# Latent attention on one core: the four sequences of a group taken in turn inside each key piece and each value page, with six units of keys held instead of four

## Chip, cores and metric

The kernel is one program on one core of a Trainium2 chip. Its metric is the time of one execution in device microseconds. Engines are named as in the profile: PE multiplies matrices (PEld is its weight load), DVE, ACT and POOL work on rows, SP only issues transfers. Transfers (DMA) that SP, ACT and POOL issue run on the core's 16 DMA engines.

## The reference, cut to what matters

One step of a two-layer decoder. Layer 0 has, beside a linear recurrence, an attention over latent keys. For the 512 prompt rows it is causal attention with 8 heads; for 8 sampled sequences of 4 new rows each it is attention over 4096 past rows, held in pages of 128 rows that a table points to, and over the 4 new rows. This change touches only the part for the 8 sequences:

```python
def one(args):
    pt, ql, qp, cn, kn = args
    cp = ckv_pool[pt].reshape(-1, KV_LORA)
    kp = kpe_pool[pt].reshape(-1, QK_ROPE)
    s_past = (jnp.einsum('qhc,kc->hqk', ql, cp) + jnp.einsum('qhr,kr->hqk', qp, kp)).astype(jnp.float32) * SM_SCALE
    s_new = (jnp.einsum('qhc,kc->hqk', ql, cn) + jnp.einsum('qhr,kr->hqk', qp, kn)).astype(jnp.float32) * SM_SCALE
    s_new = jnp.where(causal, s_new, -jnp.inf)
    p = jax.nn.softmax(jnp.concatenate([s_past, s_new], -1), axis=-1).astype(cp.dtype)
    n_past = cp.shape[0]
    return (jnp.einsum('hqk,kc->qhc', p[..., :n_past], cp)
            + jnp.einsum('hqk,kc->qhc', p[..., n_past:], cn))
```

A latent row has 256 numbers and a rotary key of 32; together they are 288, which the kernel holds turned, as three pieces of 96 rows (`keysT`). Everything is float32.

## The kernel before

The attention is one stage, `mla_layer`, between two barriers of all engines. It handles the sample tile first, then four tiles `t` of 128 prompt rows. Each prompt tile has a **prelude** (norms, projections, turns, and the output product of a tile that is two places behind, whose weights `w_out` come in parts of 1024 KB through ACT's queue) and then a **loop** over the 8 heads. Into that loop `steps_after` writes four **steps** of the sampled sequences, so that there are 16 steps in all, 8 for each of two groups of four sequences (`GB` = 4).

A step takes four pages (512 past rows) of each of the four sequences of its group. On PE it has three places, with work of the heads between them:

- `scores` (line 1280; **S** below): for each sequence `b` the product of its 32 queries with four pages of keys, as three accumulating products over the pieces `k`. Each writes 32 x 512 numbers; sequence `b` has rows 32b to 32b+31 of bank 6. A wait for the keys of `b` stands ahead of its three products.
- `turn_probs` (line 1291): four turns of the exponentials.
- `values` (line 1313; **V** below): for each sequence four accumulating products of 32 x 256 over its pages, into rows 32b to 32b+31 of bank 0, with a wait for its values ahead.

Between S and the turns, DVE takes a maximum (line 1576) and ACT the exponentials (line 1451). DVE's `add` (line 1592) follows V.

What one sequence needs in one step is a **unit**: four pages, so 4 x 144 KB of keys and 4 x 128 KB of values. There are 64 units. SP loads the key units in order into a ring of `KRING` = 4 buffers (`load_keys`, line 1221): unit n is issued when the scores of unit n-4 are done (semaphore `ps`, which S raises once for each sequence). POOL loads the value units into a ring of `RING` = 6 (`load_values`, line 1204) in the same way, by semaphore `gv`, which V raises once for each sequence. Ahead of its four or six first units a queue waits for nothing in the loop.

Two large buffers have other uses. `x` holds the rows of the residual, five tiles, and SP loads it whole early in the stage; DVE first touches tile `t` of it in the prelude two places later (`add_out`). `proj` holds the projections, read for the last time when the norms of the fourth prompt tile are done, inside the third loop.

Of the kernel before, what the change touches and what calls it, by code (L numbers as in the profile page):

```python
# [1094 lines left out]
def mla_layer(nc, base, A, proj, mixed_a, x, O):  # L1095
# [8 lines left out]
    RING, KRING = 6, 4  # L1104
    OC = 256
    ORDER = [SAMP] + list(range(SAMP))
    with Stage(nc, "mla") as st:
# [29 lines left out]
        keys = sb("keys", [QH, KRING, JP, 3, PAGE])  # L1137
# [67 lines left out]

        w_out_dram = A["w_out_e"].rearrange("(k p) n -> p k n", p=P)
# [7 lines left out]
        with nc.Block() as block:  # L1214
            @block.sync
            def _(sp):
                def load_keys(n):
                    if n >= KRING:
                        sp.wait_ge(ps, n - KRING + 1)
                    for i, page in enumerate(four_pages(mybir.EngineType.SP, n)):  # L1220
                        sp.dma_start(keys[:, n % KRING, i, :, :].rearrange("p a b -> p (a b)"),
                                     A["keysT"][bass.ds(page, 1), :, :].rearrange("a p x -> p (a x)")).then_inc(kin[n % KRING], 16)
# [12 lines left out]
                for dst, src in ((x[:, :, :], A["x0"].rearrange("(t p) d -> p t d", p=P)), (gain[:, :], A["ln1_g0"].partition_broadcast(P)),  # L1235
                                 (shift[:, :], A["ln1_b0"].partition_broadcast(P))):
                    sp.dma_start(dst, src).then_inc(x_in, 16)
                for n in range(KRING, UNITS):
                    load_keys(n)
# [22 lines left out]
            def _(pe):  # L1262
                mmul, turn = nc.tensor.matmul, nc.tensor.transpose

                def scores(u):

                    g, j = u // STEPS, u % STEPS - 1
                    for b in range(GB):
                        s = GB * g + b
                        cols = slice(s * ROWS, (s + 1) * ROWS)  # L1270
                        if j < 0:
                            for k in range(3):
                                mm = mmul(bank[b * ROWS:(b + 1) * ROWS, 6, 0:SEG], qlT[:, k, cols], knT[:, k, s * SEG:(s + 1) * SEG],
                                          start=k == 0, stop=k == 2)
# [19 lines left out]
                def values(u):  # L1294
# [5 lines left out]
                    if j < 0:  # L1300
                        pe.wait_ge(new_in, 16 * (g + 1))
                    for b in range(GB):
                        o = bank[b * ROWS:(b + 1) * ROWS, 0, 0:KV]
                        cols = slice(b * ROWS, (b + 1) * ROWS)
                        if j < 0:
# [1876 lines left out]
```

## Time and profile before

| what | value |
|---|---|
| median of 3 runs | 4314.55 us (4309.15 to 4316.36) |
| the profiled execution | 4321.03 us, its span 4318.8 us |
| PE busy | 3806.8 us, 88% of the span |
| DVE, ACT, POOL busy | 64%, 23%, 36% |
| DMA | 1168.40 MB, mean 271 GB/s |
| mean granted clock of PE | 0.933 of full speed |

The profiled execution is 6.5 us longer than the median; 2.2 us of it lie outside the span. The attention stage is a seventh or so of the span; no row of the page's list of costliest groups belongs to it above the fifteenth. A busy PE says little in this stage, since several products overlap there; what ends a wait says more.

### The profile page before, as it was taken

Reading aid. Unit: us, or ns where it says so; the run is one execution under the profiler, and the core shown is the slowest. Engines: PE = TensorE matmul, PEld = TensorE weight load, DVE = VectorE, ACT = ScalarE, POOL = GpSimd, SP = SyncE. Lnnn points to the kernel's source line nnn. Section 1 sums busy time; section 2 is a strip of 40 time slices with the busy share of each in tenths; the row PEclk is TensorE's granted clock in tenths of the full one; section 3 lists DMA queues with packets and bytes.
Section 4 is the critical chain, followed back from the end, with each engine's and each line's share of the span. In section 5 each row is a group of like instructions: output and inputs, shape, how many; then the busy total and the mean of one; then the engine's idle time right before and its main releaser. Section 6 shows DMA issues by size and latency. Waiting matters only on the chain. (4 is left out here: it accounts for less than half of the span.)

```text
span 4318.8 us, 50665 instructions
## 1 busy us (share of the span) xinstructions
PE 3806.8 (88%) x17166; PEld 2825.2 (65%) x17166; DVE 2763.9 (64%) x6184; ACT 1006.7 (23%) x2810; POOL 1551.9 (36%) x1332
## 2 busy tenths in 40 slices
PE   9798958888899989989898789968999899898986
PEld 4477844454777767767676544546777677676765
DVE  0155532222599988887776713355999888877767
ACT  0132201121122245431010012211222555310100
POOL 0021213332035365565554300000263665655543
PEclk9898879898999999989999899978999999899998
DMA  3100057775569799999999675413697999999996
GB/s 131 43 16 17 28 162 188 205 209 162 196 235 345 296 388 417 416 410 376 396 395 397 253 269 174 161 59 140 238 350 295 389 417 416 404 388 395 402 392 250
DMA packets 374218, 1168.40 MB, mean 271 GB/s; under 512 B 36914, under 2 KB 163523, under 8 KB 345994
## 3 DMA queue, kind: packets, MB, share of 16 engines
q0 software_dynamic: 159920, 570.80, 34.5%
q1 hardware_dynamic: 187386, 518.08, 32.9%
q10 hardware_dynamic: 26656, 76.29, 4.6%
q8 instruction: 138, 2.26, 0.2%
q14 instruction: 118, 0.97, 0.1%
HBM read 1091.93 MB, written 68.59 MB: 269 GB/s over the span
## 5 line engine op out<-in xcount | busy, mean ns | idle before, releaser
L2046 POOL DMA_INDIRECT peer_ru<-in_u_rows,peer_expert x512 | 803.0, 1568 | 1659.0 <-DVE peer_dot L2355 812.9
L2124 PE MATMUL peer_bank<-peer_xT,peer_u 128*128 128x288 f32 x4096 | 1029.4, 409 | 1.6 <-ACT peer_held L2251 1.6
L2124 PEld LDWEIGHTS peer_bank<-peer_xT,peer_u 128*128 128x128 f32 x4096 | 774.4, 192 | 205.4 <-issue 3.3
L2345 DVE SCALAR_TENSOR_TENSOR y<-peer_rv,peer_weight,y 128x1024 f32<-128x1024 f32 x512 | 656.7, 1283 | 80.2 <-issue 50.4
L2355 DVE CUSTOM_DVE_ANT_0 peer_ru<-peer_ru,x 128x1024 f32<-128x1024 f32 x512 | 623.4, 1218 | 39.4 <-DMA peer_ru<-in_u_rows,peer_expert 39.2
L2054 POOL DMA_INDIRECT peer_rv<-in_v_rows,peer_expert x512 | 538.0, 1051 | 229.4 <-issue 145.1
L2175 PE MATMUL peer_bank<-peer_u,region 128*128 128x288 f32 x1664 | 428.1, 421 | 62.4 <-DMA region<-in_v 62.4
L2175 PEld LDWEIGHTS peer_bank<-peer_u,region 128*128 128x128 f32 x1664 | 327.9, 198 | 160.0 <-DMA region<-in_v 67.1
L2175 PE MATMUL peer_bank<-region,peer_u 128*128 128x288 f32 x1536 | 376.4, 406 | 0.0
L2197 ACT ACTIVATE peer_act_g<-peer_dot 128x1 f32<-128x1 f32 x512 | 103.5, 202 | 1151.8 <-DVE peer_dot L2355 1142.8
L2494 DVE TENSOR_TENSOR peer_hidden<-peer_hidden,peer_bank 128x288 f32<-128x288 f32 x496 | 221.0, 451 | 225.9 <-PE peer_bank L2175 224.4
L2175 PEld LDWEIGHTS peer_bank<-region,peer_u 128*128 128x128 f32 x1536 | 292.3, 190 | 80.2
L2145 PE MATMUL peer_bank<-region 128*128 128x128 f32 x1152 | 172.4, 298 | 83.5 <-DVE region L2438 83.2
L2660 PE MATMUL mlstm_bank<-mlstm_w_in,mlstm_xT 128*128 128x448 f32 (+1 forms) x560 | 222.6, 554 | 22.5 <-DMA mlstm_w_in<-in_w_in_o 22.4
L1204 POOL DMA_DIRECT2D mla_vals<-in_cache_ckv x256 | 139.9, 546 | 279.8 <-PE mla_bank L1313 195.5
L2145 PEld LDWEIGHTS peer_bank<-region 128*128 128x128 f32 x1152 | 160.8, 208 | 112.6 <-DVE region L2438 84.6
L2660 PEld LDWEIGHTS mlstm_bank<-mlstm_w_in,mlstm_xT 128*128 128x128 f32 x560 | 108.4, 198 | 124.0 <-issue 107.1
L2255 ACT ACTIVATE peer_hidden<-peer_bank 128x288 f32<-128x288 f32 x200 | 82.0, 410 | 422.7 <-PE peer_bank L2124 422.7
L351 PE MATMUL rwkv_bank<-rwkv_solve 128*128 128x512 f32 (+2 forms) x480 | 172.3, 521 | 7.3 <-DMA rwkv_solve<-in_w_in_e 7.3
L2199 ACT ACTIVATE peer_weight<-peer_act_g,peer_gate 128x1 f32<-128x1 f32 x512 | 150.8, 295 | 16.6
L351 PEld LDWEIGHTS rwkv_bank<-rwkv_solve 128*128 128x128 f32 x480 | 88.7, 195 | 89.5 <-issue 77.1
L1280 PE MATMUL mla_bank<-mla_keys,mla_qlT 96*32 96x512 f32 x384 | 123.4, 618 | 19.8 <-DMA mla_keys<-in_keysT 19.7
(519 smaller groups left out, 4917.6 us busy)
## 6 DMA issues: line engine op xcount, KB each, us to landing
peer_u<-in_uT SPq DMA_DIRECT2D x128, 1024.0 KB, 9.1
peer_u<-in_v SPq DMA_DIRECT2D x32, 2048.0 KB, 12.6
region<-in_v SPq DMA_DIRECT2D x32, 2048.0 KB, 14.0
mlstm_w_in<-in_w_in_o SPq DMA_DIRECT2D x30, 1792.0 KB, 7.3
mla_keys<-in_keysT SPq DMA_DIRECT2D x256, 144.0 KB, 5.2
mla_vals<-in_cache_ckv POOLq DMA_DIRECT2D x256, 128.0 KB, 5.1
peer_held<-in_wq SPq DMA_DIRECT2D x16, 2048.0 KB, 8.2
scratch_early<-peer_hidden ACTq DMA_DIRECT2D x50, 576.0 KB, 9.7
```

The source lines that it names most:

```text
L351: mm = mmul(bank[:, in_bank(i), 0:m], xT[:, k, t * P:(t + 1) * P], w_in_ring[:, n % 2, k, 0:m], start=k == 0, stop=k == KD - 1)
L1204: eng.dma_start(vals[:, n % RING, i, :], A["cache_ckv"][bass.ds(page, 1), :, :].rearrange("a p x -> p (a x)")).then_inc(vin[n % RING], 16)
L2046: pool.indirect_dma_start(ru[:, n % U_ROWS, :], None, u_rows, bass.IndirectOffsetOnAxis(ap=expert[:, T, k:k + 1], axis=0)).then_inc(ru_in[ ...
L2054: pool.indirect_dma_start(rv[:, n % V_ROWS, :], None, v_rows, bass.IndirectOffsetOnAxis(ap=expert[:, T, k:k + 1], axis=0)).then_inc(rv_in[ ...
L2124: mm = mmul(bank[:, UNIT_BANKS[i], 0:TD], u[:, h % URING, i % 2, k, :], xT[:, k, :], start=k == 0, stop=k == KD - 1)
L2145: mm = mmul(bank[:, b % 4, i * NK:(i + 1) * NK], rowhot[:, b % 4, i, :], colhot[:, b % 4, i, :], start=True, stop=True)
L2175: mm = mmul(bank[:, SUM_BANKS[m % 6], 0:TD], v[g % 2][:, j, c * P:(c + 1) * P], part_w, start=j == 0, stop=j == GI - 1)
L2199: a_(weight[:, n:n + 1], act_g[:, n:n + 1], ACT.Identity, scale=gate[:, T, k:k + 1]).then_inc(weight_ok, 1)
L2345: V.scalar_tensor_tensor(out=y[:, T, :], in0=rv[:, n % V_ROWS, :], scalar=weight[:, n:n + 1], in1=y[:, T, :], op0=ALU.mult, op1=ALU.add).t ...
L2355: V.tensor_tensor_reduce(r, r, x[:, T, :], 1.0, 0.0, ALU.mult, ALU.add, dot[:, n:n + 1]).then_inc(dot_ok, 1)
L2494: tt(yT[:, c, :], yT[:, c, :], bank[:, SUM_BANKS[m % 6], 0:TD], ALU.add).then_inc(added, 1)
L2660: mm = mmul(o[:, 0:m], xT[:, k, t * P:(t + 1) * P], w[:, n % 2, k, 0:m], start=k == 0, stop=k == KD - 1)
```

## The change

In S the loops over `k` and `b` change places: the waits for all four sequences' keys come first, then for each piece one product of each sequence. In V likewise: the waits for all four sequences' values, then for each page one product of each sequence. The number and the shapes of the products stay the same. `ps` and `gv` are still raised once for each sequence, but now all four at the end of S and of V.

The ring of keys has six buffers, two of which are not memory of their own: they lie in `x`, tiles 2 to 4 (first 96 of its 128 rows), and from unit 48 on in `proj`. So `x` is loaded in two transfers: tiles 0 and 1 early, tiles 2 to 4 after the scores of unit 47, ahead of unit 50 on SP's queue. DVE waits for the second one in the prelude of the last prompt tile.

```diff
-    RING, KRING = 6, 4
+    RING, KRING = 6, 6
+    OWN, LATE = 4, 3 * 4 * GB
...
-        keys = sb("keys", [QH, KRING, JP, 3, PAGE])
+        keys = sb("keys", [QH, OWN, JP, 3, PAGE])
...
+        x_rows, proj_rows = (a[0:QH].rearrange("p a b -> p (a b)") for a in (x[:, 2:TILES, :], proj[:, :, :]))
+        UNIT = JP * 3 * PAGE
+
+        def key_unit(n):
+
+            i = n % KRING
+            if i < OWN:
+                return keys[:, i, :, :, :]
+            home = x_rows if n < LATE else proj_rows
+            return home[:, (i - OWN) * UNIT:(i - OWN + 1) * UNIT].rearrange("p (i k x) -> p i k x", i=JP, k=3)
+
...
                     if n >= KRING:
                         sp.wait_ge(ps, n - KRING + 1)
+                    if n >= LATE and n % KRING >= OWN:
+                        sp.wait_ge(norm, TILES)
...
-                for dst, src in ((x[:, :, :], A["x0"].rearrange("(t p) d -> p t d", p=P)), (gain[:, :], A["ln1_g0"].partition_broadcast(P)),
+                x0 = A["x0"].rearrange("(t p) d -> p t d", p=P)
+                for dst, src in ((x[:, 0:2, :], x0[:, 0:2, :]), (gain[:, :], A["ln1_g0"].partition_broadcast(P)),
                                  (shift[:, :], A["ln1_b0"].partition_broadcast(P))):
                     sp.dma_start(dst, src).then_inc(x_in, 16)
                 for n in range(KRING, UNITS):
+                    if n == LATE + 2:
+                        sp.wait_ge(ps, LATE)
+                        sp.dma_start(x[:, 2:TILES, :], x0[:, 2:TILES, :]).then_inc(x_in, 16)
                     load_keys(n)
...
-                    for b in range(GB):
-                        s = GB * g + b
-                        cols = slice(s * ROWS, (s + 1) * ROWS)
-                        if j < 0:
-                            for k in range(3):
...
-                        else:
-                            n = (g * JB + j) * GB + b
-                            pe.wait_ge(kin[n % KRING], 16 * JP * (n // KRING + 1))
-                            o = bank[b * ROWS:(b + 1) * ROWS, 6, :].rearrange("p (i x) -> p i x", i=JP)
-                            for k in range(3):
-                                mm = mmul(o, qlT[:, k, cols], keys[:, n % KRING, :, k, :], start=k == 0, stop=k == 2)
-                            mm.then_inc(ps, 1)
+                    unit = lambda b: (g * JB + j) * GB + b
+                    if j >= 0:
+                        for b in range(GB):
+                            pe.wait_ge(kin[unit(b) % KRING], 16 * JP * (unit(b) // KRING + 1))
+                    for k in range(3):
+                        for b in range(GB):
+                            s = GB * g + b
+                            cols = slice(s * ROWS, (s + 1) * ROWS)
...
+                                o = bank[b * ROWS:(b + 1) * ROWS, 6, :].rearrange("p (i x) -> p i x", i=JP)
+                                mm = mmul(o, qlT[:, k, cols], key_unit(unit(b))[:, :, k, :], start=k == 0, stop=k == 2)
+                                if k == 2:
+                                    mm.then_inc(ps, 1)
...
-                            for i in range(JP):
-                                mm = mmul(o, ppT[:, i, cols], vals[:, n % RING, i, :], start=i == 0, stop=i == JP - 1)
-                            mm.then_inc(gv, 1)
+                        pe.wait_ge(vin[unit(b) % RING], 16 * JP * (unit(b) // RING + 1))
+                    for i in range(JP):
+                        for b in range(GB):
+                            mm = mmul(out(b), ppT[:, i, cols(b)], vals[:, unit(b) % RING, i, :], start=i == 0, stop=i == JP - 1)
+                            if i == JP - 1:
+                                mm.then_inc(gv, 1)
...
                         if past == 0:
                             dve.wait_ge(x_in, 48)
+                        if past == 2:
+                            dve.wait_ge(x_in, 64)
```

The order of PE's instructions in the second step of the first prompt tile, before (a row gives line, result and operands, shape and count; `mla_keys` is the ring of keys, `mla_vals` that of values, `mla_KT`, `mla_prob` and `mla_Vs` are the heads, `mla_pp` the exponentials of the step):

```order
L1280 MATMUL mla_bank<-mla_keys,mla_qlT 32x512 x12
L1411 MATMUL mla_bank<-mla_KT,mla_qT 128x128
L1418 MATMUL mla_bank<-const_base,mla_prob 128x128
L1424 MATMUL mla_bank<-mla_Vs,mla_probT 128x64
L1291 MATMUL mla_bank<-const_base,mla_pp 128x128 x4
L1411 MATMUL mla_bank<-mla_KT,mla_qT 128x128
L1418 MATMUL mla_bank<-const_base,mla_prob 128x128
L1424 MATMUL mla_bank<-mla_Vs,mla_probT 128x64
L1313 MATMUL mla_bank<-mla_vals,mla_ppT 32x256 x16
```

And the same place after the change, where two of this step's four units lie in `x`:

```order
L1299 MATMUL mla_bank<-x,mla_qlT 32x512 x2
L1299 MATMUL mla_bank<-mla_keys,mla_qlT 32x512 x2
L1299 MATMUL mla_bank<-x,mla_qlT 32x512 x2
L1299 MATMUL mla_bank<-mla_keys,mla_qlT 32x512 x2
L1299 MATMUL mla_bank<-x,mla_qlT 32x512 x2
L1299 MATMUL mla_bank<-mla_keys,mla_qlT 32x512 x2
L1433 MATMUL mla_bank<-mla_KT,mla_qT 128x128
L1440 MATMUL mla_bank<-const_base,mla_prob 128x128
L1446 MATMUL mla_bank<-mla_Vs,mla_probT 128x64
L1311 MATMUL mla_bank<-const_base,mla_pp 128x128 x4
```

Still twelve products of scores; the first six rows show three rounds, one for each piece, each over four sequences. Nothing else on PE has moved.

SP's queue after the initial transfers, before, where `x` comes whole once four units of keys are issued:

```order
L1234 DMA mla_wuk<-in_w_uk_e 128x2x512
L1234 DMA mla_wuv<-in_w_uv_e 128x2x512
L1237 DMA x<-in_x 128x5x1024
L1237 DMA mla_gain<-in_ln_g 128x1024
L1237 DMA mla_shift<-in_ln_b 128x1024
L1197 TENSOR_LOAD mla_pages
```

SP's queue after the change between units 49 and 50, in the prelude of the last prompt tile, where the larger part of `x` comes now:

```order
L1235 DMA mla_keys<-in_keysT 96x384
L1235 ISA
L1235 DMA mla_keys<-in_keysT 96x384
L1256 DMA x<-in_x 128x3x1024
L1198 TENSOR_LOAD mla_pages
L1198 ISA x8
L1235 ISA
L1235 DMA mla_keys<-in_keysT 96x384
```

Three fifths of the transfer of `x` have moved behind 44 more units of keys, and one transfer is added to SP's queue. Early in the stage two more units of keys stand ahead of `wuk`, `wuv` and `x`.

## Rows read from the trace of the kernel before

**Rows 1.** Busy time by stretch: the attention stage.
```profile
core 0: us, PE busy (x) PEld busy (x) DVE busy (x) ACT busy (x) POOL busy (x), PEclk, DMA share, GB/s
587.00:1112.00 525.00, 421.14 (x2064) 246.35 (x2064) 145.27 (x419) 95.91 (x237) 141.56 (x259) 0.87 0.70 196
```
**Rows 2.** Busy time by stretch: the four loops, and the prelude before the fourth.
```profile
658.90:728.00 69.10, 59.44 (x276) 24.95 (x275) 15.38 (x56) 13.09 (x41) 26.99 (x50) 0.90 0.89 221
...
759.90:831.50 71.60, 61.78 (x299) 27.34 (x298) 20.12 (x66) 15.82 (x43) 26.78 (x49) 0.90 0.84 237
...
873.10:941.60 68.50, 60.96 (x323) 29.56 (x321) 20.98 (x66) 17.63 (x43) 25.91 (x48) 0.95 0.85 235
941.60:974.60 33.00, 28.78 (x142) 21.96 (x142) 10.06 (x22) 4.73 (x10) 9.06 (x17) 1.00 0.66 191
974.60:1051.30 76.70, 68.36 (x346) 33.21 (x344) 16.79 (x47) 19.03 (x42) 21.85 (x40) 0.89 0.70 189
```
**Rows 3.** Timeline of PE, loop of prompt tile 2: start, us, instructions [idle before].
```profile
873.18 5.43 PE L1280 MATMUL mla_bank<-mla_keys,mla_qlT 96*32 96x512 f32 x24
...
883.83 3.95 PE L1313 MATMUL mla_bank<-mla_vals,mla_ppT 128*32 128x256 f32 x29
887.40 0.62 PE L1280 MATMUL mla_bank<-mla_keys,mla_qlT 96*32 96x512 f32 x1
...
894.19 2.76 PE L1280 MATMUL mla_bank<-mla_keys,mla_qlT 96*32 96x512 f32 x6 [1.69 <-DMA mla_keys<-in_keysT]
...
901.30 3.95 PE L1313 MATMUL mla_bank<-mla_vals,mla_ppT 128*32 128x256 f32 x29
```
**Rows 4.** Timeline of PE, loop of prompt tile 3, one step at half clock.
```profile
995.86 5.33 PE L1280 MATMUL mla_bank<-mla_keys,mla_qlT 96*32 96x512 f32 x6 [2.76 <-DMA mla_keys<-in_keysT]
```
**Rows 5.** Line L1280 alone in the first and last S of the first loop.
```profile
658.90:664.40 5.50, 5.43 (x24) 1.50 (x24) 1.00 0.02 7
...
707.00:718.30 11.30, 9.18 (x24) 2.05 (x24) 1.00 1.07 254
```
**Rows 6.** Line L1313 alone in the third V of the first loop.
```profile
703.40:708.10 4.70, 4.59 (x32) 2.39 (x32) 1.00 1.07 242
```
**Rows 7.** Products of the new rows' values: timeline, then the clock of that stretch.
```profile
836.48 1.08 PE L1306 MATMUL mla_bank<-mla_vnew,mla_ppT 16*32 16x256 f32 x8 [0.34 <-ACT mla_ppT L1458]
...
836.30:838.00 1.70, 1.08 (x8) 0.20 (x8) 0.31 (x1) 0.12 (x1) 1.17 (x3) 0.50 0.82 194
```
**Rows 8.** One record's duration (ns min/median/max), lines L1306 and L1313.
```profile
L1306 PE MATMUL mla_bank<-mla_vnew,mla_ppT x16: 628/630/632, 637.7 to 836.9; 16*32 16x256 f32 x16
...
L1313 PE MATMUL mla_bank<-mla_vals,mla_ppT x512: 378/379/637, 668.7 to 1050.9; 128*32 128x256 f32 x171
```
**Rows 9.** SP's queue: first four key units, then the first loop's keys.
```profile
592.40 12.76 SPq L1221 DMA_DIRECT2D mla_keys<-in_keysT  x16
...
663.24 61.62 SPq L1221 DMA_DIRECT2D mla_keys<-in_keysT  x64
```
**Rows 10.** Page, DMA issues: KB each, median us from issue to landing.
```profile
mla_keys<-in_keysT SPq DMA_DIRECT2D x256, 144.0 KB, 5.2
mla_vals<-in_cache_ckv POOLq DMA_DIRECT2D x256, 128.0 KB, 5.1
```
**Rows 11.** Timeline of POOL: the first unit of values in a loop.
```profile
674.30 1.72 POOL L1204 DMA_DIRECT2D mla_vals<-in_cache_ckv  x3 [34.69 <-PE mla_bank L1313]
```
**Rows 12.** Busy time by stretch: 10 us each in the first loop.
```profile
680.00:690.00 10.00, 8.54 (x44) 4.83 (x43) 3.67 (x13) 5.09 (x12) 4.63 (x9) 0.83 1.00 259
...
700.00:710.00 10.00, 8.30 (x56) 4.38 (x55) 4.56 (x21) 2.67 (x10) 5.17 (x10) 1.00 1.07 242
```
**Rows 13.** Between S and V, second and third step of the fourth loop.
```profile
1001.20:1009.70 8.50, 8.50 (x33) 6.15 (x33) 3.11 (x10) 5.33 (x10) 1.13 (x3) 0.56 1.08 302
1018.70:1023.50 4.80, 4.80 (x32) 3.74 (x32) 3.16 (x9) 3.43 (x8) 2.48 (x5) 1.00 0.92 266
```
**Rows 14.** PE's waits in the last prelude: us in total, times, longest.
```profile
PE mla_bank L1342 <- DMA mla_w_out<-in_w_out_e: 1.2, 1, 1.2
```

More of the change, by code:

```diff
@@ L1219, in load_keys @@
                         sp.wait_ge(ps, n - KRING + 1)
+                    if n >= LATE and n % KRING >= OWN:
+                        sp.wait_ge(norm, TILES)
                     for i, page in enumerate(four_pages(mybir.EngineType.SP, n)):
-                        sp.dma_start(keys[:, n % KRING, i, :, :].rearrange("p a b -> p (a b)"),
+                        sp.dma_start(key_unit(n)[:, i, :, :].rearrange("p a b -> p (a b)"),
                                      A["keysT"][bass.ds(page, 1), :, :].rearrange("a p x -> p (a x)")).then_inc(kin[n % KRING], 16)
@@ L1267, in scores @@
                     g, j = u // STEPS, u % STEPS - 1
[L1268 to L1272 removed]
+                    unit = lambda b: (g * JB + j) * GB + b
[6 more added lines that the diff above has]
+                            cols = slice(s * ROWS, (s + 1) * ROWS)
+                            if j < 0:
                                 mm = mmul(bank[b * ROWS:(b + 1) * ROWS, 6, 0:SEG], qlT[:, k, cols], knT[:, k, s * SEG:(s + 1) * SEG],
                                           start=k == 0, stop=k == 2)
[L1275 to L1281 removed]
+                            else:
+                                o = bank[b * ROWS:(b + 1) * ROWS, 6, :].rearrange("p (i x) -> p i x", i=JP)
+                                mm = mmul(o, qlT[:, k, cols], key_unit(unit(b))[:, :, k, :], start=k == 0, stop=k == 2)
+                                if k == 2:
+                                    mm.then_inc(ps, 1)
                     if j < 0:
@@ L1301, in values @@
                         pe.wait_ge(new_in, 16 * (g + 1))
-                    for b in range(GB):
-                        o = bank[b * ROWS:(b + 1) * ROWS, 0, 0:KV]
-                        cols = slice(b * ROWS, (b + 1) * ROWS)
-                        if j < 0:
-                            mm = mmul(o, ppT[0:SEG, 0, cols], vnew[:, b, :], start=True, stop=True)
-                            if b == GB - 1:
-                                mm.then_inc(s_pv, 1)
-                        else:
-                            n = (g * JB + j) * GB + b
-                            pe.wait_ge(vin[n % RING], 16 * JP * (n // RING + 1))
-                            for i in range(JP):
-                                mm = mmul(o, ppT[:, i, cols], vals[:, n % RING, i, :], start=i == 0, stop=i == JP - 1)
-                            mm.then_inc(gv, 1)
+                    out = lambda b: bank[b * ROWS:(b + 1) * ROWS, 0, 0:KV]
+                    cols = lambda b: slice(b * ROWS, (b + 1) * ROWS)
+                    if j < 0:
+                        for b in range(GB):
+                            mm = mmul(out(b), ppT[0:SEG, 0, cols(b)], vnew[:, b, :], start=True, stop=True)
+                        mm.then_inc(s_pv, 1)
+                        return
+                    unit = lambda b: (g * JB + j) * GB + b
+                    for b in range(GB):
+                        pe.wait_ge(vin[unit(b) % RING], 16 * JP * (unit(b) // RING + 1))
+                    for i in range(JP):
+                        for b in range(GB):
+                            mm = mmul(out(b), ppT[:, i, cols(b)], vals[:, unit(b) % RING, i, :], start=i == 0, stop=i == JP - 1)
+                            if i == JP - 1:
+                                mm.then_inc(gv, 1)
                 def group_end(g):
```

## Prediction

> **What bounds it now.** I read the busy time by stretch first. The attention stage takes 525 us [rows 1]; everything outside it stays as it is, since barriers close it off. Inside it the four loops take 69.1, 71.6, 68.5 and 76.7 us, 285.9 in all, 17.9 a step [rows 2]. Next the timeline of PE in one loop [rows 3]: an S whose keys are all there takes 5.43 us, a V 4.59 [rows 6]; S and V overlap by about 1 us where a V is followed by the next S (V starts at 883.83, S at 887.40). From the end of S to V it is 4.4 us here (896.95 to 901.30), and 4.8 in the fourth loop at full clock [rows 13]. So a step that waits for nothing takes about 5.4 + 4.4 + 3.6 = 13.4 us; the 4.5 us above that are waits for keys. The last S of the first loop took 11.3 us for the same 24 records [rows 5].
>
> Two things make keys late, and the views show both. SP gets to a unit only when one of four buffers is free, and needs (12.76 - 1.9) / 3 = 3.6 us for each [rows 9]; and the DMA engines are full: shares of 1.00 to 1.08 at 242 to 259 GB/s in the first loop [rows 12]. The reader should see that PE is busy and yet not the bound in the later steps of a loop.
>
> **What the change does to S and V.** Six records of one sequence alone take 2.76 us [rows 3], and 5.33 at half clock [rows 4]. If four sequences run side by side, S takes about that instead of 5.43. Do they? The products of the new rows' values already stand in the new order, four sequences next to each other. Their eight records took 1.08 us at half clock, and one of them 0.63 [rows 7, 8]: two rounds of four, the second 0.45 behind the first. So four do run together, with 16 rows of contraction; at 96 and 128 rows no row here shows four. Today's 24 records in 5.43 us are already faster than the 4 x 2.76 of a file, so sequences do overlap there. I take four. V is then eight rounds: at full clock 7 x 0.22 + 0.38 = 1.9 us, at half clock 7 x 0.45 + 0.63 = 3.8. PE's own chain thus loses 2.7 us in S and 2.7 in V, 5.4 a step, 86 us over 16 steps at most.
>
> **What the six key units and the later release do.** Keys set the pace, so the loop must be counted by their cycle. Before, S released buffers one by one; now all four come free at its end. But two of the next step's four units are there already, and only two stand between S and the next S. From a release to SP's first transfer it is about 1.6 us (the first sequence is done near 661.7, the transfer goes out at 663.24, [rows 9]); the second unit follows 3.6 us later, its last transfer 1.5 after that, and 5.2 us pass to landing [rows 10]. S to S: 2.8 + 1.6 + 3.6 + 1.5 + 5.2 = 14.7 us at full clock, 17.3 with S at half clock. Values have the same shape, with six buffers as before: POOL's first transfer of the first loop, at 674.30 [rows 11], is 15.4 us after S began, some 2 us behind V's first sequence (5.4 + 4.4 + 3.6).
>
> A loop is three cycles, S, the way to V, and V. At full clock: 44.1 + 2.8 + 4.4 + 1.9 = 53 us. At half clock: 51.9 + 5.3 + about 7 (8.5 in the fourth loop [rows 13], less in the first, which has smaller heads) + 3.8 = 68 us.
>
> Bytes give a second bound. A unit is 0.59 MB of keys and 0.52 of values [rows 10]. Once a loop runs, 10 units of each are still to come (12 and 10 before): 11.1 MB. Keys flow from 4.3 us after its start, alone until values join near 11 us (2.8 + 4.4 + 1.9 + 2), at 0.59 MB in 3.6 us; the other 10 MB at 255 GB/s take 39 us. The last keys land near 50 us, then S, way and V: 58. The same count on the loops of before (values join at 15.4 us, 12.3 MB) gives 57 + 2.7 + 4 + 4.6 = 68, and 69.1 was measured, so I trust it to a few us. Hence 58 at full clock rather than 53.
>
> **The clock.** It is granted 0.89 to 0.95 in the loops [rows 2], where PE is 86 to 89% busy. After the change S and V are 4.7 us of some 15, the wait ahead of S is one piece of 3 to 6 us, and no longer filled with single sequences' products. Where PE stood still in the rows, the clock fell: S with 2.76 us of waiting is followed by a stretch at 0.56 in which the same way to V took 8.5 us instead of 4.8 [rows 4, 13]. I take loops halfway between the bounds, (58 + 68) / 2 = 63 us, against 71.5 now: 8.5 x 4 = 34 us gained.
>
> The Trainium skill (TensorE: Matmul & The Clock Gate, "HAM oscillation — how this bites in real kernels") speaks against more: bursts of matmuls shorter than the DMA waits between them run throttled each time. By it every S and V would be at half clock, the loops 68 us and the gain 14. The rows agree that waits bring the clock down, not that it stays down.
>
> **Small terms.** The second transfer of `x`, 1.5 MB, 6 us at 255 GB/s, goes out in the fourth prelude ahead of the last 14 key units. That prelude has 33 us with a DMA share of 0.66 [rows 2], so 11 us of room; the units behind it are needed only at the loop. DVE's `add_out` needs `x` half-way through, some 20 us after its issue. PE's wait for `w_out` there is 1.2 us [rows 14] and may grow by 0 to 6; I take 2. Early in the stage two more key units (7 us of SP) stand ahead of `wuk` and `wuv`, which go out some 7 us after 605 [rows 9] and are first used in the first prompt tile's prelude, well before 658.9: nothing, hidden by the norms and projections of the sample tile; if that cover were gone it would cost those 7 us. SP's new waits cost nothing: unit 50 needs unit 44's scores, which now come at the same moment as unit 47's, and the norms are done inside the third loop. Preludes that begin at half clock more often: 0 to 8 us, I take 2. Instructions: the same number on PE.
>
> **Sum.** 34 - 2 - 2 = 30 us. The profiled execution took 4321.0; 4291 would follow. The median lies 6.5 lower: 4314.6 - 30 = 4285 us, 0.7% faster.
>
> **Rivals.**
> - *DMA keeps up.* If landings stay at 5.2 us and the clock holds, loops take 53 to 58 us: 54 to 74 gained, 4 lost again, 4245 to 4265. For it: over whole loops the DMA share is 0.70 to 0.89 [rows 2]. Against: rows 12 and the waits above.
> - *Half clock throughout.* Loops at 68: 14 - 4 = 10 gained, 4305.
> - *Not side by side.* If 96 and 128 rows of contraction don't run four at a time, S and V stay near 5.4 and 4.6 and only the two key units help: 1.2 MB less in each loop, 4.6 us, of which the late release takes back 2 to 3 (S starts only when all four are there). 6 to 10 us gained at most: 4304 to 4315, no change.
> - *Slower: the late release.* SP now sits idle until S ends, then all transfers of the step come in a burst next to POOL's. If that burst lands in 8 us instead of 5.2 and S is at half clock, the cycle is 20.1 us and the loop 60.3 + 16.1 = 76: 20 lost, with the small terms 24, 4338. It decides from a cycle of 18.1 us, landings of 6.0 at half clock. For it: shares over 1. Against: four units of each kind in 18.1 us are 245 GB/s, which the engines give today [rows 12].
>
> **Chances.** The forecast (gain of 12 to 54) 0.65; DMA keeps up 0.12; half clock throughout 0.08, half of it inside 0.2%; not side by side 0.07; slower 0.08, a third of it inside 0.2%. A measurement here tells 0.2%, 8.6 us, from no change. Faster 0.82, same 0.12, slower 0.06. With 8 in 10: from the full-clock loops with a little more, 4254, to the half-clock ones, 4306.
>
> **What would show it.** S of 2.8 us at full clock with all four records of a round starting together; V of 1.9; S to S of 15 to 17 us; the DMA share in loops above 0.9; the granted clock of the loops at 0.7 to 0.8; four loops of 250 us in all. It would be wrong if S still takes 5 us at full clock, if the cycle stays near 18, or if preludes grow by more than a few us.

## The result and the profile after

Twelve runs each, side by side: before 4321.09 us (4309.15 to 4334.53), after 4299.91 (4294.85 to 4311.30). The ratio is 0.9949, 95% interval 0.9936 to 0.9962: 22 us less (16 to 28), where 30 were forecast and 4285 us. Faster, inside the range, and smaller than predicted.

Busy time by stretch, columns as in [rows 1]: the stage up to 1085 us, the four loops, and the prelude before the fourth.

```profile
587.00:1085.00 498.00, 335.62 (x2064) 213.26 (x2064) 144.91 (x419) 95.31 (x236) 141.72 (x259) 0.79 0.74 206
...
658.90:719.70 60.80, 39.11 (x276) 17.55 (x276) 15.55 (x57) 13.10 (x41) 26.26 (x48) 0.72 0.91 227
751.90:818.20 66.30, 40.41 (x299) 19.35 (x298) 20.00 (x66) 15.84 (x43) 26.23 (x48) 0.74 0.85 239
858.30:923.30 65.00, 41.23 (x322) 21.50 (x321) 20.94 (x65) 17.65 (x43) 26.33 (x48) 0.76 0.91 248
962.40:1025.10 62.70, 43.19 (x346) 22.48 (x344) 16.48 (x46) 18.95 (x42) 21.85 (x40) 0.84 0.75 213
...
923.30:962.40 39.10, 31.14 (x142) 23.60 (x142) 10.13 (x22) 4.73 (x10) 8.74 (x16) 0.91 0.74 200
```

Against [rows 2] the loops went from 285.9 us to 254.8 (31.1 less), and the fourth prelude from 33.0 to 39.1. From the first S to the last V it is 366.2 us instead of 392.4. This stretch is the measure below. PE's busy time in a loop fell from 59 to 68 us to 39 to 43, and its granted clock from 0.89 to 0.95 down to 0.72 to 0.84: PE, busy for 163.9 us of 254.8, now stands still for a third of a loop.

Timeline of PE in the loop of prompt tile 2, the places of [rows 3]; then the clock of the first V and the third S.

```profile
866.41 1.93 PE L1334 MATMUL mla_bank<-mla_vals,mla_ppT 128*32 128x256 f32 x32
870.14 2.78 PE L1299 MATMUL mla_bank<-mla_keys,mla_qlT 96*32 96x512 f32 x24 [1.80 <-DMA mla_keys<-in_keysT]
...
883.24 3.64 PE L1334 MATMUL mla_bank<-mla_vals,mla_ppT 128*32 128x256 f32 x32 [5.82 <-DMA mla_vals<-in_cache_ckv]
893.49 1.07 PE L1299 MATMUL mla_bank<-x,mla_qlT 96*32 96x512 f32 x2 [6.61 <-DMA mla_keys<-in_keysT]
...
913.09 1.07 PE L1299 MATMUL mla_bank<-mla_keys,mla_qlT 96*32 96x512 f32 x2 [6.59 <-DMA x<-in_keysT]
```
```profile
866.40:868.40 2.00, 1.95 (x33) 0.94 (x32) 0.32 (x3) 1.04 (x3) 0.00 (x0) 1.00 0.64 186
893.40:898.90 5.50, 5.41 (x25) 1.26 (x25) 0.00 (x0) 0.00 (x0) 3.74 (x7) 0.50 1.09 282
```

S takes 2.78 us for its 24 records at full clock, 2.4 GHz (5.43 before) and V 1.93 (4.59). At half clock, 1.2 GHz, they take 5.35 (893.49 to 898.84) and 3.64. The longest waits are on keys, 6.6 us ahead of the third S and of the fourth; the second V waits 5.8 us for its values. S to S is 11.8, 23.4 and 19.6 us in this loop.

In the second loop the third S waited longest. PE's longest waits there (total, times, longest), then the DMA answer for 20 us of it (count, KB each, median us to landing), and the share of the DMA engines in 10 of them:

```profile
PE mla_bank L1299 <- DMA mla_keys<-in_keysT: 16.3, 2, 12.4
```
```profile
DMA packets 4329, 6.46 MB, mean 307 GB/s; under 512 B 547, under 2 KB 3708, under 8 KB 4328
...
q0 software_dynamic: 932, 2.54, 39.7%
q1 hardware_dynamic: 1527, 2.01, 33.4%
q10 hardware_dynamic: 1869, 1.90, 31.6%
...
mla_w_out<-in_w_out_e ACTq DMA_DIRECT2D x2, 1024.0 KB, 20.5
mla_keys<-in_keysT SPq DMA_DIRECT2D x8, 144.0 KB, 10.0
x<-in_keysT SPq DMA_DIRECT2D x8, 144.0 KB, 13.9
```
```profile
782.00:792.00 10.00, 1.91 (x12) 0.68 (x16) 0.00 (x0) 0.00 (x0) 4.88 (x10) 0.50 1.06 319
```

Here the next tile's two parts of `w_out` (2 MB) travel beside this step's keys. The engines are full, three queues take 32 to 40% each, and a key transfer lands after 10 to 14 us, where the median of the whole kernel before is 5.2 [rows 10]. The change didn't bring this about: in the kernel before, the keys that travelled beside the same two parts (778 to 802 us) took as long.

```profile
mla_keys<-in_keysT SPq DMA_DIRECT2D x24, 144.0 KB, 10.1
```

The Trainium skill (DMA: Bandwidth & Descriptors, "Queues, rings and completion order") says that each DMA engine takes turns, packet by packet, between the queues that have work. Shares of about a third fit that; the turns themselves show in no row here, and the packets of the three queues (932, 1527 and 1869) are not equally many.

Starts of the first three S in the first loop (of the second and third S the first two records), SP's queue there, and the fourth prelude (PE's wait, then the products):

```profile
659.10 2.78 PE L1299 MATMUL mla_bank<-mla_keys,mla_qlT 96*32 96x512 f32 x24
...
671.16 1.07 PE L1299 MATMUL mla_bank<-x,mla_qlT 96*32 96x512 f32 x2 [3.04 <-DMA mla_keys<-in_keysT]
...
689.49 1.07 PE L1299 MATMUL mla_bank<-mla_keys,mla_qlT 96*32 96x512 f32 x2 [4.76 <-DMA x<-in_keysT]
```
```profile
663.41 12.36 SPq L1235 DMA_DIRECT2D mla_keys<-in_keysT  x16
678.00 5.20 SPq L1235 DMA_DIRECT2D x<-in_keysT  x8
```
```profile
PE mla_bank L1364 <- DMA mla_w_out<-in_w_out_e: 4.8, 1, 4.8
```
```profile
936.56 7.07 PE L1364 MATMUL mla_bank<-mla_w_out,mla_mT 128*128 128x256 f32 x32
...
949.30 9.51 PE L1364 MATMUL mla_bank<-mla_w_out,mla_mT 128*128 128x256 f32 x32 [4.80 <-DMA mla_w_out<-in_w_out_e]
```

SP's first transfer goes out 1.5 us after S's end (661.88), as forecast, and SP needs 3.5 us for a unit: (12.36 - 1.9) / 3, where 1.9 is for the four transfers of the last unit. The wait for `w_out` grew from 1.2 us [rows 14] to 4.8, and the 32 products behind it take 9.51 us instead of 7.07.

### The profile page after: what moved, and what is told of

The parts are those of the page before. It is cut to its first block and busy times, and to the rows that moved or that the text cites. A ratio compares the mean times of both kernels' runs of the same rounds, so it can differ in the third digit from the quotient of the medians.

```text
span 4297.6 us, 50735 instructions
## 1 busy us (share of the span) xinstructions
PE 3721.8 (87%) x17166; PEld 2789.0 (65%) x17166; DVE 2763.9 (64%) x6184; ACT 1007.7 (23%) x2810; POOL 1550.5 (36%) x1332
## 3 DMA queue, kind: packets, MB, share of 16 engines
q1 hardware_dynamic: 187402, 518.08, 33.2%
## 5 line engine op out<-in xcount | busy, mean ns | idle before, releaser
L2115 PE MATMUL peer_bank<-peer_xT,peer_held 128*128 128x288 f32 x512 | 135.4, 419 | 0.0
## 6 DMA issues: line engine op xcount, KB each, us to landing
peer_u<-in_v SPq DMA_DIRECT2D x32, 2048.0 KB, 12.7
region<-in_v SPq DMA_DIRECT2D x32, 2048.0 KB, 13.7
```

Source lines behind the costliest of these rows:

```text
L2115: mm = mmul(bank[:, c % 2, 0:m], wq[:, i % 2, k, c % 4 * P:(c % 4 + 1) * P], cols[:, k, :], start=k == 0, stop=k == KD - 1)
```

## The experiments

All timed runs in one table. "Stretch" is first S to last V; the loops are read from windows as above. Each kernel's ratio is to the kernel before, run beside it on the same chip.

| kernel | ratio to before (95%) | loops, us | sum | fourth prelude | stretch |
|---|---|---|---|---|---|
| before | 1 | 69.1, 71.6, 68.5, 76.7 | 285.9 | 33.0 | 392.4 |
| the change | 0.9949 (0.9936 to 0.9962) | 60.8, 66.3, 65.0, 62.7 | 254.8 | 39.1 | 366.2 |
| ring only | 0.9934 (0.9911 to 0.9957) | 65.7, 66.2, 64.5, 66.8 | 263.1 | 35.8 | 370.7 |
| order only | 1.0115 (1.0095 to 1.0135) | 80.2, 86.5, 83.9, 82.9 | 333.5 | 32.9 | 437.6 |
| new S only | 0.9960 (0.9946 to 0.9975) | 62.5, 66.5, 66.4, 64.6 | 260.1 | 35.9 | 367.6 |
| new V only | 0.9965 (0.9950 to 0.9981) | 63.5, 69.2, 69.1, 64.1 | 265.8 | 35.4 | 373.2 |
| filled waits | 0.9940 (0.9919 to 0.9962) | 59.6, 67.2, 66.2, 61.9 | 254.8 | 33.9 | 359.5 |
| `x` later | 0.9937 (0.9918 to 0.9956) | 63.0, 66.5, 66.0, 63.0 | 258.5 | 33.2 | 362.5 |
| half of values | 0.9908 (0.9882 to 0.9933) | 58.7, 63.8, 63.9, 63.1 | 249.5 | 32.8 | 353.5 |
| fixed pages | 0.9907 (0.9890 to 0.9925) | 56.4, 63.2, 59.8, 59.6 | 239.0 | 34.4 | 345.9 |
| numbers early | 0.9936 (0.9920 to 0.9953) | 56.7, 60.3, 60.9, 63.5 | 241.4 | 33.6 | 347.2 |
| numbers early, half of values | 0.9832 (0.9810 to 0.9853) | 52.9, 55.8, 55.7, 54.3 | 218.6 | 32.9 | 323.1 |
| numbers early, `x` later, old order | 0.9953 (0.9937 to 0.9969) | 59.1, 70.9, 69.5, 67.0 | 266.5 | 32.8 | 372.5 |
| numbers early, `x` later | 0.9900 (0.9880 to 0.9921) | 59.5, 60.4, 62.1, 62.8 | 244.8 | 32.9 | 350.0 |

**The two halves of the change.** Ring only keeps the six key units and puts S and V back as they were; order only keeps the new S and V with four key units and `x` loaded whole.

```diff
 # order only
-    RING, KRING = 6, 6
+    RING, KRING = 6, 4
 # ring only: in S (and in the same way in V)
-                    for k in range(3):
-                        for b in range(GB):
+                    for b in range(GB):
+                            pe.wait_ge(kin[n % KRING], 16 * JP * (n // KRING + 1))
+                            for k in range(3):
```

> Six key units as in the change, but S and V in their old order, sequence by sequence. Theory A (the loop's pace is the cycle from a release of key buffers to the landing of the units that the next step lacks; the order shortens S and V inside it, the ring cuts the units it waits for from four to two): S of 5.4 us, V of 4.6, but two units are there early and the others are released one by one, so S seldom waits; a step nears the 13.4 us of a step without waits, held back by bytes: loops of 60 to 66 us, 250 in all, and the time within 0.2% of the change itself, 4295 to 4310. Rival B (PE's shorter chain is what pays, the ring only makes room): loops of 69 to 71 us, the time within 0.2% of the kernel before. Rival C (the bytes pay, 1.2 MB less in each loop): loops 4.6 us shorter, 267 us in all, 4300 to 4305.

> The new order of S and V, but four key buffers and x loaded whole, as before. Theory A: now all four key units of the next step are issued only after S has ended: S to S is 2.8 + 1.6 + 3 x 3.6 + 1.5 + 5.2 = 22 us at full clock, 24.5 at half: loops of 75 to 84 us against 71.5, the time 14 to 50 us above the kernel before, 4330 to 4370. Rival B (PE's shorter chain pays): loops of 58 to 65 us as in the change, 4295 to 4305.

Windows of the loops, ring only and then order only:

```profile
650.78:716.46 65.68, 56.07 (x276) 23.85 (x275) 15.43 (x56) 13.04 (x41) 26.88 (x50) 0.84 0.86 227
748.40:814.55 66.15, 56.93 (x299) 26.29 (x298) 20.06 (x66) 15.82 (x43) 26.78 (x49) 0.92 0.89 249
854.48:918.96 64.48, 58.69 (x322) 29.72 (x321) 20.91 (x65) 17.63 (x43) 26.23 (x48) 0.92 0.89 256
954.71:1021.50 66.79, 63.01 (x345) 32.55 (x344) 16.69 (x45) 19.14 (x42) 21.85 (x40) 0.90 0.69 200
sum 263.10, PE 234.70 PEld 112.41 DVE 73.08 ACT 65.63 POOL 101.74; mean PE 58.67 PEld 28.10 DVE 18.27 ACT 16.41 POOL 25.44
```
```profile
642.10:722.30 80.20, 39.22 (x276) 16.95 (x275) 15.36 (x56) 13.05 (x41) 26.22 (x48) 0.66 0.62 177
...
sum 333.47, PE 174.47 PEld 86.49 DVE 72.73 ACT 65.81 POOL 100.52; mean PE 43.62 PEld 21.62 DVE 18.18 ACT 16.45 POOL 25.13
```

Order only makes PE cheaper by 76 us (174.5 us busy in the loops, 250.5 before) and the loops 48 us longer than before, at a DMA share of 0.62 in the first: with four buffers, released together, neither PE nor the DMA engines are full, and each step waits for four units issued after the S before it. That is the price of the late release, together with S's wait for all four units at its start; no run has one without the other. The ring alone gives what the whole change gives: in the loops the change is 8.3 us better, in the stretch 4.5, and the two ratios overlap. So the ring pays; without it the new order costs 50 us.

Rival C for the ring, fewer bytes in a loop, is too small. Length times GB/s of the windows gives 62.8 MB in the four loops before and 61.2 with the ring only; 1.6 MB are 6 us at 255 GB/s, and the loops lost 22.8. What went is waiting for keys inside S: the 16 S, waits included, take 143 us before and 119 with the ring only (87 would be 16 S without a wait). Theory A had the loops at 250 us, too good by 13.

**One new half of the order each**, both with the ring. The edits are those above, for V and for S.

> Six key units and the new order in S alone; V goes sequence by sequence. Theory A: V of 4.6 us instead of 1.9 to 3.6, but its value buffers come free one by one, from its start on, so values are asked for about as early; it fills PE's wait and keeps the clock up: loops of 60 to 66 us, within 0.2% of the change. Rival B: V's 2.7 us are lost in every step, 43 us: as slow as the kernel before or slower, 4320.

> Six key units and the new order in V alone; S goes sequence by sequence and releases key buffers one by one, from 2.6 us after its start. Theory A: the keys' cycle is no longer than in the change, since the first release comes as early as the change's; S at full clock 5.4 us: loops of 60 to 66 us, within 0.2% of the change. Rival B: S's 2.7 us are lost in every step, 4320.

Sums of the loops, new S only and then new V only:

```profile
sum 260.08, PE 195.47 PEld 102.72 DVE 72.75 ACT 65.21 POOL 100.83; mean PE 48.87 PEld 25.68 DVE 18.19 ACT 16.30 POOL 25.21
```
```profile
sum 265.77, PE 197.54 PEld 93.47 DVE 72.92 ACT 65.22 POOL 100.69; mean PE 49.39 PEld 23.37 DVE 18.23 ACT 16.30 POOL 25.17
```

Each takes about 38 us off PE's busy time and within 3 us nothing off the loops; both together, in the change, take 71 us and 8.3. So PE is hardly what the loops wait for once the ring is there.

**The clock.** Unused products of 128x512 fill PE's waits ahead of S, none, two, five and five in the four steps of a loop.

```diff
+                        for _ in range((0, 2, 5, 5)[j % 4]):
+                            mmul(bank[:, 6, :], C["ident"], wuv[:, 0, :], start=True, stop=True)
```

> The change, with products that nothing uses on PE just ahead of each S that waits for keys (two ahead of a loop's second S, five ahead of the third and fourth, each 128 x 512 by 128 rows into bank 6, which S overwrites). They keep PE busy while it waits. Theory A (in the change S runs at half clock because PE stood still ahead of it, and S is part of the keys' cycle): S of 2.8 us at full clock in the later steps, 2.5 us less in each cycle, 10 to 20 us less in all than the change. Rival D (the bytes pace the loop, the clock costs nothing there): S is shorter and the wait ahead of it longer by as much; the time of the change within 0.2%, or longer by what filling delays S.

The third step of the second loop with the filling (five unused products are ten records), then its S; then the sum of the loops:

```profile
785.79 5.40 PE L1289 MATMUL mla_bank<-mla_wuv,const_base 128*128 128x512 f32 x10
792.67 2.78 PE L1301 MATMUL mla_bank<-mla_keys,mla_qlT 96*32 96x512 f32 x24 [1.48 <-DMA mla_keys<-in_keysT]
```
```profile
sum 254.80, PE 195.81 PEld 97.12 DVE 72.92 ACT 65.41 POOL 100.69; mean PE 48.95 PEld 24.28 DVE 18.23 ACT 16.35 POOL 25.17
```

S ran in 2.78 us in 14 of 16 steps (4 of 16 in the change), and the loops take the same 254.8 us. The time from the second S to the fourth, summed over the four loops, is 161 us with the filling and 159 without: a quicker S only lengthened the wait behind it. That the clock as a whole costs nothing isn't shown: V ran at full clock in 6 steps with the filling and in 11 without, so slower V may hide a gain.

**The second transfer of `x`**, cut in two: tile 2 where it was, tiles 3 and 4 behind the last key units.

```diff
-                        sp.dma_start(x[:, 2:TILES, :], x0[:, 2:TILES, :]).then_inc(x_in, 16)
+                        sp.dma_start(x[:, 2:3, :], x0[:, 2:3, :]).then_inc(x_in, 16)
...
+                sp.dma_start(x[:, 3:TILES, :], x0[:, 3:TILES, :]).then_inc(x_in, 16)
```

> The change, but the second transfer of x brings only tile 2 (0.5 MB) in the fourth prelude; tiles 3 and 4 follow behind the last key units. Theory A: the fourth prelude grew by 6 us because 1.5 MB of x stood ahead of parts of w_out (PE's wait 4.8 us instead of 1.2, and half clock after it); 1 MB less takes 3 to 6 us off, the prelude near 34 us. Rival E (the prelude grew because of the ring's own transfers): it stays at 38 to 39 us.

The fourth prelude, at full clock throughout:

```profile
916.60:949.79 33.19, 29.00 (x143) 21.85 (x143) 10.16 (x22) 4.73 (x10) 8.74 (x16) 1.00 0.75 200
```

The prelude is back at 33 us, as Theory A expected. But the transfer as the cause isn't shown. Eight other kernels of the table bring tiles 2 to 4 in one transfer as the change does, and their fourth preludes take 32.8 to 35.9 us, with waits of 0.8 to 2.5 us for `w_out`; 39.1 stands in the one profile of the change alone. There the transfer went out 5.6 us ahead of the prelude and landed after 12.6 us, at 930.3; the part of `w_out` that PE waited for was issued ten us later, on ACT's queue:

```profile
917.68 0.41 SPq L1256 DMA_DIRECT2D x<-in_x  x1
...
940.21 3.83 ACTq L1224 DMA_DIRECT2D mla_w_out<-in_w_out_e  x2
```
```profile
x<-in_x SPq DMA_DIRECT2D x1, 1536.0 KB, 12.6
```

So with the same transfer the prelude grew by 0 to 3 us in those eight profiles; why it grew by 6 in the change stays open. In the time no gain can be told: the ratio overlaps the change's.

**Bytes or issuing?** Half of the values leaves out half of each value row from the seventh unit on. Fixed pages takes a unit by one transfer of four neighbouring pages instead of the pages that the table names, without reading a page number. (Both compute other numbers for these sequences.) Numbers early keeps the kernel's computation: the four page numbers are read ahead of the wait for a buffer, and without the check of their bounds, on SP and on POOL.

```diff
 # half of values
+                w = KV if n < RING else KV // 2
-                eng.dma_start(vals[:, n % RING, i, :], A["cache_ckv"][bass.ds(page, 1), :, :].rearrange("a p x -> p (a x)"))
+                eng.dma_start(vals[:, n % RING, i, 0:w], A["cache_ckv"][bass.ds(page, 1), :, 0:w].rearrange("a p x -> p (a x)"))
 # fixed pages (values in the same way)
-                    for i, page in enumerate(four_pages(mybir.EngineType.SP, n)):
-                        sp.dma_start(key_unit(n)[:, i, :, :].rearrange("p a b -> p (a b)"),
-                                     A["keysT"][bass.ds(page, 1), :, :].rearrange("a p x -> p (a x)")).then_inc(kin[n % KRING], 16)
+                    sp.dma_start(key_unit(n).rearrange("p i k x -> p i (k x)"),
+                                 A["keysT"][JP * n:JP * (n + 1), :, :].rearrange("a p x -> p a x")).then_inc(kin[n % KRING], 16)
 # numbers early (values in the same way)
+                    numbers = four_pages(mybir.EngineType.SP, n)
                     if n >= KRING:
                         sp.wait_ge(ps, n - KRING + 1)
...
-                    for i, page in enumerate(four_pages(mybir.EngineType.SP, n)):
+                    for i, page in enumerate(numbers):
```

> The change, with half of each row of the past values left out of the transfers from the seventh unit on (128 of 256 numbers; what stays in the buffer is used), so 0.26 MB instead of 0.52 a unit and as many transfers. Theory A: most of the cycle is SP's issue and waiting for a landing; landings shorten by 1 to 2 us with emptier engines: loops 58 to 61 us instead of 63.6, 10 to 20 us less in all. Rival D (bytes pace the loop): 5.2 MB of 22 in the four loops' later steps less, 20 us at 255 GB/s, and the clock stays up: loops near 55, 30 to 40 us less.

> The change, with each unit of keys and of values taken by one transfer of four neighbouring pages instead of four transfers of the pages that the table names; no page number is read. Bytes and rows of a transfer are as before; the pages are other ones, so the outputs of these sequences are other numbers. In the change SP takes about 12.4 us to issue four units of keys once it is free to (16 issues), some 3.1 to 3.6 us a unit with its page numbers, and ten units of a loop are issued after the first S. Theory A (the loops wait for the issuing of the ten key units): one issue a unit takes about 0.5 us, so the chain from the first S to the fourth, 46 to 52 us now, falls by 10 us or more; loops of 50 to 56 us where the change has 60.5, 66.2, 65.0 and 62.6; 215 to 225 us in all instead of 254, and some 4265 us. Theory B (the loops wait for the bytes of the transfers, at 240 to 260 GB/s): loops as in the change, 250 to 256 us in all, 4295 to 4300 us. Theory C (four transfers side by side land sooner than one large one): loops longer than the change's.

> The change, with the four page numbers of a unit read ahead of the wait for its buffer instead of behind it, on SP and on POOL, and without the check of each number against its bounds. Theory A (the issuing of key units paces the loops): about 1 us of 3.1 to 3.6 us a unit goes where SP has a queue to work off, and all of it on the first unit behind each wait: loops 3 to 8 us shorter each, 225 to 242 us in all, 4272 to 4288 us. Theory B (bytes): loops as in the change, 250 to 256 us, 4295 to 4300 us.

> The kernel with page numbers read ahead of the waits and without their bounds checks, and besides half of each value row left out of the transfers from the seventh unit on (so the outputs of these sequences are other numbers), as in the run on half the values. That run took about 1.2 us off a loop (249.5 instead of 254 us). Theory A+B (issuing was the pace of the change, and with the page numbers early it is the bytes: DMA share 0.95 and 248 to 270 GB/s in its first three loops): now the 10 to 12 units of values that land in a loop, 0.26 MB less each, some 2.6 MB or 10 us at 260 GB/s, do count: loops 5 to 10 us shorter, 205 to 222 us in all where the page numbers alone gave 239, and 4255 to 4272 us. Theory C (the landing of a key unit behind its own queue paces, whatever the values' bytes): 235 to 239 us, 4283 to 4288 us.

Numbers early: SP's queue in the first loop, then the loops; below them the sum of fixed pages and that of numbers early with half of the values.

```profile
661.64 8.84 SPq L1238 DMA_DIRECT2D mla_keys<-in_keysT  x16
```
```profile
658.70:715.40 56.70, 36.78 (x276) 17.23 (x275) 15.46 (x56) 13.05 (x41) 26.22 (x48) 0.73 0.95 248
747.40:807.70 60.30, 39.22 (x300) 19.49 (x298) 20.23 (x66) 15.82 (x43) 26.24 (x48) 0.77 0.95 270
848.00:908.85 60.85, 41.54 (x323) 21.19 (x321) 20.98 (x66) 17.62 (x43) 26.23 (x48) 0.80 0.94 271
...
sum 241.35, PE 164.16 PEld 83.00 DVE 73.17 ACT 65.41 POOL 100.54; mean PE 41.04 PEld 20.75 DVE 18.29 ACT 16.35 POOL 25.13
```
```profile
sum 239.00, PE 163.56 PEld 82.63 DVE 72.87 ACT 65.64 POOL 34.17; mean PE 40.89 PEld 20.66 DVE 18.22 ACT 16.41 POOL 8.54
```
```profile
sum 218.63, PE 157.00 PEld 82.22 DVE 72.80 ACT 65.52 POOL 100.43; mean PE 39.25 PEld 20.56 DVE 18.20 ACT 16.38 POOL 25.11
```

Read them as a two by two. Fewer bytes alone: 5 us off the four loops. Quicker issuing alone (16 transfers in 8.84 us instead of 12.36): 13.4 off. Both: 36.2 off, 22.7 of them by the same cut of bytes that gave 5 before. (The expectation has 239 us for numbers early, read from a window that cut off a V; 241.4 is right. Rival D's 5.2 MB are too few: 40 units of values at 0.26 MB less are 10.5 MB, some 40 us at 255 GB/s.) So neither limit stands alone: each cut gives far more once the other is made. In numbers early the first three loops have a DMA share of 0.94 to 0.95, and there the bytes give 22.7 of their 40 us.

PE's waits in the four loops, for keys and for values, tell where it went: 65 and 10 us in the change, 54 and 11 with half of the values, 42 and 21 with numbers early, 13 and 35 with both. The gain lies on the keys' side, which is SP's; but the edit touches POOL's queue too, and no run has it on one queue alone. With both cuts the wait for values is the larger one.

That issuing comes first and bytes second holds in the loops and in the stretch (12.7 us off by bytes, 19.0 by issuing, 43.1 by both). The ratios to before put it the other way round: 18, 6 and 51 us better than the change, each ratio give or take 6 to 11 us. That both together give far more than the sum stands in all three.

Fixed pages, with next to no issuing left, comes out at 239.0 us, within 2.4 of numbers early. My expectation for it (215 to 225 us) was too good, since I had not yet counted the bytes behind the issuing. Whether the early reading or the dropped check does it wasn't tried.

The ratio of numbers early, 0.9936, says less than its stretch; the run with `x` later as well, below, has the same edit and 0.9900. One profile and six executions don't settle the difference.

**Everything together**, the ring, `x` later and numbers early, with S and V in the old order and in the new one. The edits are those above.

> The ring of six with S and V in the order of before, the second transfer of x for one tile behind S's second step and for two tiles behind the last key units (fourth prelude about 33 us instead of 39), and page numbers read ahead of the waits without bounds checks. If the ring with the old order is worth 0.9934, the late transfer of x 0.0003 to 0.0012 and the page numbers (Theory A) 12 to 30 us of loops, the time is 4262 to 4280 us; by Theory B it is 4280 to 4288 us.

> The change with page numbers read ahead of the waits, without bounds checks, and with the second transfer of x for one tile only, the other two behind the last key units. The page numbers alone gave loops of 239 us and a fourth prelude of some 34 us already, so the late transfer has little left to give there: 4280 to 4290 us if both hold; below 4280 only if the 0.8 MB less of x inside the first loop shortens it as well; over 4290 if x's transfer behind the last key units takes the place of keys or of the next stage's weights.

Sums of the loops, old order and then new:

```profile
sum 266.50, PE 234.27 PEld 108.40 DVE 73.07 ACT 65.26 POOL 104.95; mean PE 58.57 PEld 27.10 DVE 18.27 ACT 16.32 POOL 26.24
```
```profile
sum 244.75, PE 174.55 PEld 89.48 DVE 72.92 ACT 65.63 POOL 100.61; mean PE 43.64 PEld 22.37 DVE 18.23 ACT 16.41 POOL 25.15
```

In the old order quicker issuing gives nothing (266.5 against 263.1 with the ring only). The trace shows where it went: the first three S of a loop hardly wait (5.4 us each), and the fourth takes 16 to 20 us in the last three loops. In the second loop SP had issued the last keys for it by 785 us, and they landed some 20 us later:

```profile
mla_keys<-in_keysT SPq DMA_DIRECT2D x9, 144.0 KB, 20.0
```

There the keys, issued early, took longer to land. In the new order quicker issuing gives 13 to 14 us of loops (254.8 to 241.4, and with `x` later 258.5 to 244.8). This is where the new order earns something: 22.5 us of stretch over the old one, and 0.9900 against 0.9953, intervals apart. The last kernel (4280.79 us, median of 6, beside 4326.98) beats both before and the change.

The other sums of the table, `x` later and then half of the values:

```profile
sum 258.45, PE 166.70 PEld 82.10 DVE 72.76 ACT 65.40 POOL 100.58; mean PE 41.67 PEld 20.53 DVE 18.19 ACT 16.35 POOL 25.15
```
```profile
sum 249.48, PE 173.37 PEld 87.50 DVE 72.84 ACT 65.48 POOL 99.24; mean PE 43.34 PEld 21.87 DVE 18.21 ACT 16.37 POOL 24.81
```

## Why the prediction was right, and where its reasons were not

- **Four sequences side by side: right.** 2.76 and 5.33 us for S, 1.9 and 3.8 for V were forecast; 2.78, 5.35, 1.93 and 3.64 were measured. Eight records over 16 rows had been enough to tell it for 96 and 128.
- **The cycle: right in form, too short a landing.** From the second S of the first loop (671.16) to the third (689.49): S 5.35, 1.5 to SP's first transfer, 3.4 to the second unit, 1.8 for its transfers, then 6.3 to landing: 18.3 us, where 17.3 were forecast with a landing of 5.2. The first cycle of a loop is shorter (11.8 to 13.7 us): in the first loop its keys land after 2.4 us, all but done when the values' first transfer goes out at 670.07. In the last three loops the third S comes 22.7 to 24.5 us after the second; there `w_out` travels beside its keys, and in the first loop it doesn't. That `w_out` is the cause is argued from this alone. The prediction's bytes left out these 2 MB of a loop.
- **Its own signs: partly against it.** S to S was to be 15 to 17 us, and a cycle near 18 was to show it wrong: the twelve cycles run from 11.8 to 24.5 and are 17.4 on average. (Before, they were 17.5, but with waits for keys inside S.) The DMA share passed 0.9 in two loops of four. Counted to the end of the fourth S, a loop lost 5.5 us; the way from there to its end lost 2.3.
- **Loops of 63 us: right size, wrong reason.** 254.8 us in all against 252. But the step "halfway between the bounds" of 58 and 68 let the clock decide, and S's clock decides nothing here: with S at full clock in 14 of 16 steps the loops took just as long. Between the bound by bytes, 58 (its terms add to 59), and the 63.7 measured lies the issuing: with next to none of it (fixed pages) a loop took 59.8 us on average, about the prediction's count of bytes. Issuing and `w_out`, which the count left out, took about the place that it gave to the clock; that 63 came out was luck.
- **What pays: wrongly shared out.** The prediction credited the shorter S and V with most of the gain, and the two key units with 6 to 10 us if that failed. Ring only measured 0.9934, some 28 us. The shorter S and V are real and nearly idle: 71 us of PE's busy time went in the loops between ring only and the change, and 4.5 us of the stretch.
- **The slower rival** had the right mechanism at the wrong price. The late release, with S's wait for all four units, costs 48 us in the loops when four buffers are all there are. With six, two units of the next step are there already, and the new order's loops are 8.3 us shorter than the old order's; that what S and V save covers the late release is argued.
- **The rule that spoke against more.** The Trainium skill's page TensorE: Matmul & The Clock Gate ("HAM oscillation") says that bursts shorter than the waits between them run throttled. The rows agree in part: 12 of 16 S ran below full clock, 11 of 16 V at full. The filled run shows that S at half clock, ahead of a wait for data, cost these loops nothing that could be measured.
- **Small terms.** The fourth prelude grew by 6.1 us, the upper end of the 0 to 6 given; 2 was taken, and eight kernels with the same transfer show growth of 0 to 3. The other preludes changed by 1.5 us at most.
- **The sum.** Loops 31.1 less (34 forecast), preludes 4.9 more (4 forecast): 26.2 in the stretch. The span fell by 21.2. The other 5 us lie behind the stretch, in stages that the change doesn't touch (the rest of its own stage takes 56.6 us in both).

Open: how much of a loop is `w_out`. At the 307 GB/s of those 20 us its 2 MB are some 7 us in three loops; no run moved it.

## What to carry to other kernels

When a change makes an engine's work shorter and releases its buffers later, try the buffers and the shorter work apart: here the two buffers gave the gain, and the new order alone lost 50 us. In a wait for data, count three things one behind the other: the time until the queue may issue, its own time for each transfer with the numbers that it must read first, and the landing beside whatever else travels then. Cutting one shows only as far as the next (in these loops bytes gave 5 us before the issuing was quicker, 23 after).

## What the runs showed of the hardware that I had not expected

- Issuing a unit of keys was dearer than moving it: SP needed 3.5 us for 0.59 MB, four transfers whose page numbers it reads from a table; that is 170 GB/s at most from that queue, and at 255 GB/s the bytes take 2.3 us. With the numbers read ahead and unchecked the issuing took about 2.3 us as well: (8.84 - 1.9) / 3. The Trainium skill (DMA: Bandwidth & Descriptors, "Issuing engines are not separate DMA queues") calls the time to start a transfer usually small beside the transfer; for these it was not.
- The order of products alone decided how many sequences worked side by side: the same 24 records took 5.43 us sequence by sequence and 2.78 in rounds, both at full clock.
- The first S began at 642.1, 650.3 to 650.9, 658.3 to 659.5 or 666.5 us in the fourteen profiles, in steps of about 8 us, though the kernels hardly differ ahead of it. So a span of one profile tells less here than a stretch inside it, and differences of some us between kernels have to be read from the stage.
